# A hybrid encoder layer: attention's DMAs issued by SP in the order of their waits, in place of ACT

## The diff under test

The helpers that issue attention's transfers move out of ACT's program and take the engine as an argument; SP calls them. `b_transfers(n)` lists a block's transfers with the unit at which each one's wait is expected to be met, sorted by it, and SP works off this list after the load of `s_wout`. A transfer waits for what frees its buffer, and all but the ring loads also for the block's first exponential. The next head's keys now wait for the first exponential of the present head, and the ring loads of the down projection stand in the same list. The next block's `stage_u` and `stage_v` weights (`ring_u`, `ring_v`) come behind the block's last output rows; ahead of the change they came as soon as their slots were free. In attention ACT's list keeps the exponentials and the squares of x. Outside attention its DMAs stay: the stores of block 0's cached keys and values, of the latents, and of x1 (L1409), and those behind block 8.

```diff
+def b_transfers(n):
+    B, at = BL[n], {}
+    for u in range(B.NU):
+        for kind, a, z in BE[n][u]:
+            at[kind, a] = u
+            if kind == "o":
+                at["o", a, z[0]] = u
+    out = [(1, "kv", 0)] if n and n + 1 < NBLK else []
+    for p in range(len(BL[n - 1].passes) if n else 0):
+        out += [(at["o", p - 1, c] + 1 if p else 0, "ring", (p, c)) for c in range(4)]
+        out += [(at["xo", p], "xo", p)]
+        out += [(at["o", p] + 3, "yo", p)] if p + 1 < len(BL[n - 1].passes) else []
+    for t in range(4 if n + 1 < NBLK else 0):
+        out.append((at["xl", t], "xl", t))
+    for t in range(min(2, B.NT)):
+        out.append((at["xr", t] + 4, "xr", t))
+    for h in range(8):
+        if B.past and h < 7 or n + 1 < NBLK and BL[n + 1].past and n + 1 > 1 and h == 7:
+            out.append((h * B.G + 1, "k", h + 1))
+            if h in (0, 2, 4, 7):
+                out.append((h * B.G + 2, "v", h // 2 + 1))
+    return sorted(out, key=lambda x: x[0])
...
+    def load_keys(e, q, n, h):
...
-            ring_u(n)
-            ring_v(n)
-            if n:
+            if n == 0:
+                ring_u(n)
+                ring_v(n)
+            else:
                 ring_gu(n - 1, 0)
                 ring_gu(n - 1, 1)
...
+            for k in range(max(0, NT - 2), NT):
+                q.wait_ge(S["st_c%d" % (k % 2)], 16 * tile_count(n, k))
+                q.wait_ge(S["st_r%d" % (k % 2)], 16 * tile_count(n, k))
+            for u, kind, a in b_transfers(n):
+                if kind == "ring":
+                    ring_o(n - 1, a[0], a[1])
+                    continue
+                sf, vf = after(("s", n, 0))
+                q.wait_ge(sf, vf)
+                if kind == "kv":
+                    sf, vf = after(("kT", n, NT - 1))
+                    q.wait_ge(sf, vf)
+                    sf, vf = after(("vv", n, NT - 1))
+                    q.wait_ge(sf, vf)
+                    store_kv(e, q, 0, SEQ, B.past, 4 + n - 1)
+                elif kind == "xo":
+                    for k in range(2, BL[n - 1].NT):
+                        q.wait_ge(STX[k], x1_count(n - 1, k))
+                    load_x1(e, q, n - 1, a)
+                elif kind == "yo":
+                    store_y(e, q, n - 1, a)
+                elif kind == "xl":
+                    if a < 2:
+                        q.wait_ge(S["v_xn2"], B.c4)
+                        q.wait_ge(STX[a], x1_count(n - 1, a) if n else 0)
+                    else:
+                        q.wait_ge(S["v_xn1"], BL[n + 1].c4 + a - 1)
+                    x_, x0, k = xe_buf(n + 1, a)
+                    ld(x_(0, 128, x0, (1, D)), x_p.d((BL[n + 1].t0 + a * 128) * D, (D, 128), (1, D)), LDX[k])
+                elif kind == "xr":
+                    load_xr(e, q, n, a)
+                elif kind == "k":
+                    if a == 8:
+                        q.wait_ge(S["st_k"], 64 + 16 * n)
+                        q.wait_ge(S["st_vb"], 256 + 64 * n)
+                    sf, vf = after(("s", n, (a - 1) * B.G))
+                    q.wait_ge(sf, vf)
+                    load_keys(e, q, n + a // 8, a % 8)
+                else:
+                    q.wait_ge(S["p_pv"], B.u0 + (2 * a - 2) * B.G)
+                    load_values(e, q, n + a // 4, a % 4)
             if n:
-                for p in range(len(BL[n - 1].passes)):
-                    for c in range(4):
-                        ring_o(n - 1, p, c)
+                store_y(e, q, n - 1, len(BL[n - 1].passes) - 1)
+            if n + 1 < NBLK:
+                ring_u(n + 1)
+                ring_v(n + 1)
+            for k in range(2, NT):
+                load_xr(e, q, n, k)
...
-                    store_kv(1, PAST, 4 * g, g)
+                    store_kv(e, q, 1, PAST, 4 * g, g)
...
-                load_keys(0, 0)
-                load_values(0, 0)
+                load_keys(e, q, 0, 0)
+                load_values(e, q, 0, 0)
...
-            if not B.s and n + 1 < NBLK:
-                sf, vf = after(("kT", n, NT - 1))
-                q.wait_ge(sf, vf)
-                sf, vf = after(("vv", n, NT - 1))
-                q.wait_ge(sf, vf)
-                store_kv(0, SEQ, B.past, 4 + n - 1)
-            for t in range(max(0, NT - 2), NT):
-                q.wait_ge(S["st_c%d" % (t % 2)], 16 * tile_count(n, t))
-                q.wait_ge(S["st_r%d" % (t % 2)], 16 * tile_count(n, t))
...
-                    if kind == "xl":
-                        if a < 2:
-                            q.wait_ge(S["v_xn2"], B.c4)
-                            q.wait_ge(STX[a], x1_count(n - 1, a) if n else 0)
-                        else:
-                            q.wait_ge(S["v_xn1"], BL[n + 1].c4 + a - 1)
-                        x_, x0, k = xe_buf(n + 1, a)
-                        e.dma_start(out=x_(0, 128, x0, (1, D)), in_=x_p.d((BL[n + 1].t0 + a * 128) * D, (D, 128), (1, D))).then_inc(LDX[k], 16)
-                    elif kind == "xs":
+                    if kind == "xs":
                         sum_in(n + 1, a)
-                    elif kind == "xr":
-                        load_xr(n, a)
-                    elif kind == "xo":
-                        if a:
-                            store_y(n - 1, a - 1)
-                        load_x1(n - 1, a)
-                if gi == min(3, G - 1):
-                    nh, nn = ((h + 1, n) if h < 7 else (0, n + 1))
-                    if nn < NBLK and BL[nn].past and nn != 0:
-                        if nn != n:
-                            q.wait_ge(S["st_k"], 64 + 16 * n)
-                            q.wait_ge(S["st_vb"], 256 + 64 * n)
-                        load_keys(nn, nh)
-                        if h % 2 == 0 and h < 6:
-                            q.wait_ge(S["p_pv"], B.u0 + h * G)
-                            load_values(nn, h // 2 + 1)
-                        elif h == 7:
-                            q.wait_ge(S["p_pv"], B.u0 + 6 * G)
-                            load_values(nn, 0)
-                    elif B.s and h < 7:
-                        load_keys(0, h + 1)
-                        if h % 2 == 0 and h < 6:
-                            q.wait_ge(S["p_pv"], B.u0 + h * G)
-                            load_values(0, h // 2 + 1)
-            if n:
-                store_y(n - 1, len(BL[n - 1].passes) - 1)
-            for t in range(2, NT):
-                load_xr(n, t)
...
-        load_x1(m, 0)
-        store_y(m, 0)
-        load_x1(m, 1)
-        store_y(m, 1)
+        for p in range(2):
+            load_x1(e, q, m, p)
+            store_y(e, q, m, p)
```

115 lines of the change are left out of this document (57 added, 58 removed).

## The program it belongs to

```python
h = rmsnorm(x, norm1_g) * (1.0 + sc1) + sh1
u, v, c_q, c_kv, k_r = split(h @ w_in)                  # 512, 512, 384, 256, 32
y_a = gelu(u) * (w_s @ gelu(v) + b_s)                   # in chunks of 128 tokens, 4 groups
q = from rmsnorm(c_q) @ w_uq                            # 8 heads of 64 + 32 rotary
ckv, krope = rmsnorm(c_kv), rope(rmsnorm(k_r))          # outputs; the sample adds cached ones
k, vv = from ckv @ w_ukv and krope                      # 8 heads, keys 96, values 64
y_b = softmax(q k^T * SCALE, block-causal in chunks of 64) vv
x1 = x + g1 * (concat(y_a, y_b) @ w_out)
gate, up = split((rmsnorm(x1, norm2_g) * (1.0 + sc2) + sh2) @ w_ffn_in)      # 2 x 2816
y = x1 + g2 * ((silu(gate) * up) @ w_ffn_out)
```

## Baseline

| | us |
|---|---|
| median of 3 runs | 2852.16 (2847.59 to 2941.95) |
| the profiled execution as a run | 2849.58 |
| its span, slowest core (core 6) | 2848.0 |
| spans of the 8 cores | 2816.1 to 2848.0 |
| PE busy | 2147.4, 75% of the span |
| ACT busy | 1122.8, 39% |
| DVE busy | 893.2, 31% |
| POOL busy | 481.6, 17% |
| HBM traffic over the span | 184 GB/s |

### Profiler output for the unedited kernel

How to read it: one execution, slowest core, us unless ns; L and a number is a source line. 1 busy time by engine, 2 the same in 40 slices (tenths; PEclk the granted TensorE clock), 3 DMA queues, 4 the chain that set the end, 5 groups by cost and what they waited for, 6 DMA issues and landing times.

```text
span 2848.0 us, 36906 instructions; the slowest of 8 cores (2816.1 to 2848.0 us)
## 1 busy us (share of the span) xinstructions
PE 2147.4 (75%) x10991; PEld 1002.9 (35%) x10991; DVE 893.2 (31%) x1181; ACT 1122.8 (39%) x2069; POOL 481.6 (17%) x1013
## 2 busy tenths in 40 slices
PE   6800004356499889889998988898889898999899
PEld 1200002234244335334443443353435344443344
DVE  0115202223534433343334323332333223332221
ACT  0110232322223423443374247435742586258720
POOL 0000003305115104102400320041004100230000
PEclk9855556567799889999999999998999999999999
DMA  7578995454743853674576366536653656355444
GB/s 212 181 235 267 294 276 168 143 169 140 250 143 133 251 196 113 212 236 150 161 222 216 106 198 202 198 114 203 197 203 112 188 189 204 124 169 171 146 133 155
DMA packets 210633, 525.43 MB, mean 184 GB/s; under 512 B 57797, under 2 KB 111621, under 8 KB 202886
## 3 DMA queue, kind: packets, MB, share of 16 engines
q1 hardware_dynamic: 124618, 365.55, 40.5%
q10 hardware_dynamic: 85824, 157.52, 17.7%
HBM read 434.85 MB, written 88.15 MB: 184 GB/s over the span
## 4 chain that ended last, share of the span: by engine, by line
PE 63%; DMA 11%; DVE 6%; POOL 6%; issue 5%; ACT 4%; ACTq 4%; SPq 2%; DVEq 0%; POOLq 0%
PE ps L881 18%; PE ps L896 11%; PE ps L1072 8%; PE ps L1044 8%; PE ps L1089 5%; POOL ST L686 4%; DMA AT<-w_ffn_in 3%; PE ps L811 3%; DVE CH L1643 2%; PE ps L920 2%; PE ps L1026 2%; ACTq L1188 2%; DMA AT<-w_ffn_out 2%; PE ps L865 1%; SPq L491 1%
## 5 line engine op out<-in xcount | busy, mean ns | idle before, releaser
L1354 ACT ACTIVATE CH<-ps 128x512 bf16<-128x512 f32 (+3 forms) x1176 | 628.6, 560 | 289.5 <-PE ps L1044 175.8
L881 PE MATMUL ps<-HF,FR 128*128 128x512 bf16 (+1 forms) x3168 | 660.6, 366 | 18.7 <-DVE UT L1541 8.1
L896 PE MATMUL ps<-FR,AT 128*128 128x512 bf16 (+1 forms) x1452 | 490.0, 396 | 23.0 <-DVE HA L1498 18.6
L881 PEld LDWEIGHTS ps<-HF,FR 128*128 128x128 bf16 x3168 | 292.3, 100 | 347.3 <-issue 41.7
L1072 PE MATMUL ps<-CH,VH 128*128 128x512 bf16 (+1 forms) x1024 | 360.7, 373 | 57.6 <-ACT CH L1354 57.1
L1044 PE MATMUL ps<-QT,KH 96*128 96x512 bf16 (+1 forms) x1024 | 360.2, 377 | 43.5 <-DMA KH<-s_k_s 36.8
L1643 DVE RECIPROCAL CH<-ps 64x512 f32<-64x512 f32 (+1 forms) x72 | 219.2, 3044 | 459.1 <-PE ps L1072 458.3
L1161 ACT ACTIVATE SG<-ps 128x512 f32<-128x512 f32 (+1 forms) x198 | 110.0, 556 | 447.2 <-PE ps L881 439.9
L686 POOL TENSOR_TENSOR ST<-ST,CF 128x1 f32<-128x1 f32 (+5 forms) x181 | 244.4, 1350 | 27.1 <-POOL ST L683 0.4
L1509 DVE TENSOR_TENSOR AT<-ps,SG 128x512 bf16<-128x512 f32 (+1 forms) x198 | 126.4, 638 | 383.4 <-PE ps L881 372.8
L838 PE MATMUL ps<-CB,VG 64*128 64x64 bf16 x8 | 0.9, 225 | 305.3 <-DVE VG L1488 304.4
(11 more groups left out here) (153 smaller groups left out, 2116.9 us busy)
## 6 DMA issues: line engine op xcount, KB each, us to landing
FR<-s_ffn_in SPq DMA_DIRECT2D x99, 1024.0 KB, 5.2
FR<-s_ffn_out SPq DMA_DIRECT2D x64, 768.0 KB, 4.8
FR<-s_ffn_out SPq DMA_DIRECT2D x64, 640.0 KB, 5.1
CH<-x_p ACTq DMA_DIRECT2D x48, 512.0 KB, 5.9
...
```

Of the source, the lines that this page charges most:

```text
L881: ins = e.matmul(PS[b](0, 128, 0, (1, B.NQ)), lhsT=FR(0, 128, base + (j % 2) * 2048 + kc * 256 + part * 128, (1, 128)), rhs=HF(0, 128, kc ...
L896: ins = e.matmul(PS[b](0, B.rows, 0, (1, 512)), lhsT=AT(0, 128, j * TB + tts[i] * B.rows, (1, B.rows)), rhs=FR(0, 128, base + (j - OCH[c][ ...
L1354: e.activation(out=CHb(0, rk, B_PT + ((B.u0 + u) % 4) * 512 + c0, (1, ncol)), in_=PS[b](0, rk, c0, (1, ncol)), func=AF.Exp, scale=SCALE).t ...
```

## Forecast, written ahead of the run

PE idles in attention, waiting for exponentials that ACT's issuing of transfers delays, and for key loads. Gains of 11 + 12 + 16 + 39 less 4 us make 74: 2849.6 - 74 = 2775 us, range 2735 to 2845.

## Measured

Run time went down by 1.6%.

The changed kernel takes 0.9841 of the kernel before, 95% interval 0.9813 to 0.9870: about 45 us faster, 1.6%, which is less than the 2% that count as faster here. Two of its four runs and one of four before fell in a slower state, with a lower granted clock on one half of the chip, and are left out; the others took 2799.24 and 2804.96 us against 2843.75 to 2852.16. The profiled execution is the one of 2799.24 us, 50.3 us under the 2849.6 against which the sum was made; measured again on another chip, the kernel gave 0.9815 (0.9783 to 0.9846), with a profiled execution of 2808.8 us. The forecast was 2775, the range 2735 to 2845.

What follows compares the result with a forecast made beforehand.

Steps and rivals of the forecast that it cites:

- Part 1: Attention starts, blocks 2 to 7: stores off ACT let exponentials start sooner, but head 1's key load limits the gain: 11 us.
- my slacks: Blocks 2 to 7: margin between head 1's keys landing and their need, 25 us in sum, less about 1 us each.
- Part 2: Block 1's attention: earlier start, no late x tile in its middle, better clock, less later down-projection weights: 12 us gain.
- Part 3: Block 0's attention: block 1's weights come behind its keys, and keys no longer wait for x: 16 us gain.
- Part 4: Pass boundaries in the middles of blocks 2 to 8: ACT's issue gone, clock regained, earlier key loads: 39 us gain.
- Part 5: SP's single ordered queue: key loads stand behind stores or weight loads, costing only in blocks 2 and 3: 4 us loss.
- Nothing much: Rival, chance 0.27: issue time saved returns as PE's waits for the transfers, in the middles too; 2800 to 2850 us.
- Slower: Rival, chance 0.08: key loads queue behind weight, x and output-row loads in blocks 2 to 4, taking 13 us; 2896 us.
- Full starts: Rival, chance 0.15: head 1's keys land before PE asks, so starts give all 46 us, not 11; 2715 to 2750.
- What would have made me wrong: Signs against the forecast: key waits over 50 us in sum outside block 0, or PE waiting for weights (FR).

Runs made afterwards that it cites:

- the kernel with late stores: Changed kernel with key and value stores behind head 1's keys on SP, and keys and values of blocks 1 to 8 issued by ACT: 0.9689, again 0.9666.

## Looking back

### Why the prediction was right or wrong, point by point

The time lies in the range and the direction is right, but the gain was 50 us (by the ratio 45) of the 74 forecast, and the 0.60 for more than 2% went to a result that is within 2%. The largest miss is part 1: the starts of blocks 2 to 7, booked with 11 us, gave nothing.

- **Part 1 (starts): the shape right, 11 forecast, 0 measured.** Stores on SP, PE's wait at the start down to 0.68 us, a first exponential 2.6 us behind the SiLU (I had said under 2.5), and the gain given back at head 1's keys: 8.01 and 7.88 us in blocks 2 and 3, shrinking to none in block 7 (in the second execution 11.07, 9.56 and 1.28). The sum failed in two terms. I let the load leave about 1 us later per block, because the stores now start behind the first exponential; counted from the last SiLU it leaves 12.3 to 14.9 us behind it where it was 8.7 to 10.1, some 4 us later. I had given SP the 5.56 us that ACT took for the four stores; SP took 6.5 to 8.7. So head 1 came forward by 11.4 us in the six blocks, not by the 19 of my slacks. And behind the stalls, with the clock at 0.50 at first, head 1 itself took 11.3 us longer, where I had taken off 8. By one execution, the stores' place on SP cost 17.8 us in blocks 2 to 7 against leaving them on ACT. Stores moved with the key load left in ACT's queue gave 32.0 us, where my figure for the full gain was 46.
- **Part 2 (block 1): 12 forecast, 12.4 measured** (13.7 and 11.0 in the two executions). The wait for down-projection weights came as told (2.9 us, in the second execution 5.8). That 12 is met owes something to luck: my terms summed to 21, and I cut them to 12 by judgement. The stores back on ACT cost block 1 5.7 us, the middles 4.9. ACT's wait for an x tile in the middle is gone.
- **Part 3 (block 0): 16 forecast, 12.8 measured** (12.5 in the second execution). Head 1's keys make PE wait 7.08 us, not 5, and ACT still waits 4.38 us for the x tile, though no longer 7.60. Why it came is not what I wrote first: with the weights ahead again the first wait is 12.66, but the attention takes only 4.1 us longer; with the keys back on ACT it takes 9 us longer. So most of the gain is that SP sends the keys without waiting for ACT, and the order of the weights is the smaller part.
- **Part 4 (middles): 39 forecast.** From head 2 on the changed kernel gained 15.9 us in blocks 2 to 7 and 14.3 in block 8, in sum 30.2, with the losses of part 5 in it. Putting the x tiles and output rows back on ACT, in the kernel with late stores, cost 31.2 us there. In block 8 the waits "issue" of the earlier trace rows are gone and PE's 10.0 us for exponentials became 0.9.
- **Part 5 (one queue): 4 us of loss forecast.** Parts 4 and 5 together were to give 35 and gave 30.2, so what the line cost behind head 2 beyond my 4 is about 5 us if part 4 was right; the two can't be told apart further. In block 3 one of the middle loads shows it: behind x tiles, output rows and a y store the key load left at 1195.8 and took 12.2 us to land, 4.58 us of wait, where I had reckoned with 5 to 9 us of landing. What I overlooked is that the line counts most at the start, where the key load stands behind the stores. The sentence "No engine waits for SP's own issue time" is wrong there: PE waits for a load that leaves behind 7.86 us of issue.
- **The rivals.** "Nothing much" named the place right, and the result lies on the edge of its band, 2800 to 2850: the profiled run, 2799.2, just below, the ratio, 2804 us, inside. Its mechanism came in part: 33.0 of the 68.7 us of waits came back as waits for keys. "Slower" had the mechanism of part 5, with 13 us of landing, seven times a block; the trace has a landing near that size (12.2 us, in the second execution 11.5) once in all, at head 5 of block 3, and the longest waits are at head 1, for a load that left late. "Full starts" did not come, and the table shows that a place behind head 1's keys and values in SP's list brings most of it: 36.8 us up to head 1 in blocks 2 to 7.
- **What would have made me wrong:** key waits outside block 0 are 38.8 and 43.1 us, under the 50 that I named; waits for weights came to 2.9 and 5.8 us. I had taken the first as a sign of failure from 50 on, though a lower sum already took most of the gain of the starts. The weights' wait I had named as a sign and, in part 2, counted on with 3 to 5 us, which does not go together.
- **The Trainium skill's rule** that starting DMAs on another engine saves only sequencer time, usually small beside the DMA (DMA: Bandwidth & Descriptors, Issuing engines are not separate DMA queues): the trace speaks against "small" on both engines here, 5.56 us on ACT and 7.86 on SP for 768 KB. Against "only" stands that head 1's key load took 7.2 us on average to land from ACT and 8.7 from SP, but there it left beside the x tiles, not behind them, so this does not speak against the rule.
